# Shared rotary key columns of a two-layer trunk: from a third column tile in split float32r to float32 products in four column strips

**Trace summary.** The page is one execution under the profiler, slowest core; times in us unless marked ns, Lnnn a source line. Parts: engine busy times, 40 slices in busy tenths (PEclk is TensorE's granted clock), DMA queues, the critical chain, the costliest instruction groups (busy, mean ns, idle before and its releaser), DMA issues.

```text
span 1128.8 us, 13636 instructions
## 1 busy us (share of the span) xinstructions
PE 1115.0 (99%) x5099; PEld 896.0 (79%) x5099; DVE 560.4 (50%) x777; ACT 426.3 (38%) x668; POOL 90.0 (8%) x136
## 2 busy tenths in 40 slices
PE   8999999999999999999999999999999999999998
PEld 7777678888888888888878765688888888888887
DVE  6678877434433433242566588665433433441321
ACT  5546445323323322131445566544322322332210
POOL 6000000001001100000212000000100100100000
PEclk9999999999999999999999999999999999999999
DMA  6512213332333232233233200133232333323341
GB/s 194 195 56 75 75 55 115 99 106 94 92 94 96 90 112 94 93 94 97 70 96 86 86 21 18 56 93 110 80 109 93 93 106 99 93 93 93 89 123 50
DMA packets 83961, 103.90 MB, mean 92 GB/s; under 512 B 9547, under 2 KB 60432, under 8 KB 83792
## 3 DMA queue, kind: packets, MB, share of 16 engines
q1 hardware_dynamic: 82848, 103.04, 29.6%
q0 software_dynamic: 1056, 0.30, 0.1%
q10 hardware_dynamic: 16, 0.00, 0.0%
HBM read 101.23 MB, written 2.10 MB: 92 GB/s over the span
## 4 chain that ended last, share of the span: by engine, by line
PE 95%; DVE 4%; ACT 1%; issue 0%; ACTq 0%; DVEq 0%
PE ps L1613 29%; PE ps L1615 29%; PE ps L1614 29%; PE ps L2027 1%; PE ps L1646 1%; PE ps L2055 1%; DVE e_pT L1240 1%; DVE w_lo L1071 1%; PE ps L2042 0%; DVE tiny L1514 0%; PE ps L1749 0%; PE ps L1679 0%; DVE e_sc L1232 0%; DVE acc L1245 0%; PE ps L1664 0%
## 5 line engine op out<-in xcount | busy, mean ns | idle before, releaser
L1071 DVE TENSOR_TENSOR w_lo<-raw,w_hi 128x1024 fp32r<-128x1024 f32 (+2 forms) x194 | 227.0, 1176 | 428.0 <-ACT w_hi L663 424.8
L663 ACT ACTIVATE w_hi<-raw 128x1024 fp32r<-128x1024 f32 (+2 forms) x194 | 196.0, 1016 | 468.4 <-PE ps L1615 452.5
L1613 PE MATMUL ps<-h_hi,w_hi 128*128 128x512 f32 x928 | 365.9, 394 | 2.3 <-DVE w_lo L1071 1.2
L1615 PE MATMUL ps<-h_hi,w_lo 128*128 128x512 f32 x928 | 361.3, 389 | 0.0
L1614 PE MATMUL ps<-h_lo,w_hi 128*128 128x512 f32 x928 | 361.2, 389 | 0.0
L1613 PEld LDWEIGHTS ps<-h_hi,w_hi 128*128 128x128 f32 x928 | 174.3, 188 | 44.2 <-issue 6.8
L1614 PEld LDWEIGHTS ps<-h_lo,w_hi 128*128 128x128 f32 x928 | 174.2, 188 | 37.2 <-issue 1.7
L1615 PEld LDWEIGHTS ps<-h_hi,w_lo 128*128 128x128 f32 x928 | 174.2, 188 | 36.5
L568 POOL TENSOR_TENSOR ffn_t<-ffn_t,row_scale 128x512 f32<-128x512 f32 x40 | 50.9, 1294 | 706.1 <-ACT ffn_t L841 706.1
L1613 PE MATMUL ps<-w_hi,act_hi 128*128 128x512 f32 x176 | 68.6, 390 | 0.0
L1615 PE MATMUL ps<-w_hi,act_lo 128*128 128x512 f32 x176 | 68.5, 389 | 0.0
(11 more groups left out here) (273 smaller groups left out, 1162.5 us busy)
## 6 DMA issues: line engine op xcount, KB each, us to landing
raw<-in_w_ffn_in SPq DMA_DIRECT2D x88, 512.0 KB, 3.5
raw<-in_w_ffn_out SPq DMA_DIRECT2D x44, 512.0 KB, 3.8
raw<-in_e_w_in SPq DMA_DIRECT2D x18, 512.0 KB, 3.7
raw<-in_o_w_in SPq DMA_DIRECT2D x8, 512.0 KB, 3.6
raw<-in_o_w_out SPq DMA_DIRECT2D x8, 512.0 KB, 3.5
x_tok<-in_x SPq DMA_DIRECT2D x4, 512.0 KB, 4.5
raw<-in_e_w_out SPq DMA_DIRECT2D x8, 256.0 KB, 3.8
raw<-in_e_w_out SPq DMA_DIRECT2D x4, 512.0 KB, 4.3
```

The lines of the kernel that those rows point to most:

```text
L663: ins = act.activation(dst, src, ACT.Copy)
L1071: ins = TT(dst, src, high, ALU.subtract)
L1613: MM(dst, st_hi, mv_hi, start=start, stop=False)
L1615: return MM(dst, st_lo, mv_hi, start=False, stop=stop)
```

**Starting point.**

- time, median of 3 (lowest, highest): 1129.93 us (1129.90, 1130.76)
- the profiled execution: its own time, its span: 1130.68 us, 1128.8 us
- TensorE busy, granted clock: 1115.0 us (99%), 0.998 of full
- VectorE, ScalarE, GpSimd busy: 560.4, 426.3, 90.0 us
- chain that ended last: TensorE 95%, VectorE 4%, ScalarE 1%
- DMA: 92 GB/s, mean

**Computes.**

```python
def rmsnorm(x, g):
    y = x * lax.rsqrt(jnp.mean(x * x, axis=-1, keepdims=True) + EPS)
    return y * g

# second (odd) layer: D_MODEL 1024, SEQ 512
h = rmsnorm(x, mix_norm[layer])
z = h @ o_w_in[i]                       # 1024 x 1696
c_u, c_v, cq, ckv, kr = jnp.split(z, [512, 1024, 1408, 1664], axis=-1)   # kr: 32 columns
yc = spatial_gating(jax.nn.gelu(c_u), jax.nn.gelu(c_v), ...)
yd = latent_attention(cq, ckv, kr, ...)

# in latent_attention
q = (rmsnorm(cq, q_a_gain) @ w_uq).reshape(b, s, 8, 96)
kv = (rmsnorm(ckv, kv_a_gain) @ w_ukv).reshape(b, s, 8, 128)
k_rope = rmsnorm(kr, k_gain[64:])       # over 32 columns
k_rope = apply_rope(k_rope, cos, sin)   # [x1*cos - x2*sin, x2*cos + x1*sin], shared by all heads
```

**Modification.** The third tile is gone from loads 96 to 99, which are split 512 columns wide. GpSimd multiplies the 32 raw rotary columns of each 128-row block by the norm gain into `kr_w`. TensorE multiplies the eight blocks with the unscaled `xT` in float32, block k into the strip of 32 partitions k % 4 of one bank, in the middle of load 99. VectorE scales that bank by the token's norm; one float32 product with the constant `join` adds the four strips and lays out the 128 rows, in the middle of load 100. `join` is half of `turn` transposed times `turn`, with its columns rearranged by ScalarE. The square, the norm and the gain then read the joined bank. The transposes of the spatial weights move from behind load 101 to behind load 102. Four semaphores are merged with others.

```diff
@@ -63,8 +63,10 @@
 
 def load_width(n):
 
-    if O_CQ <= n < O_CV:
+    if O_CQ <= n < O_CKV:
         return 768
+    if O_CKV <= n < O_CV:
+        return 512
     if n in O_UQ:
         return 768
     return 1024
...
@@ -81,6 +83,10 @@
         if source is not None:
             return [source[:, 512 * k:512 * k + 512].rearrange("p (h two c) -> p h two c", h=4, two=2) for k in range(2)]
         return [split[:, 512 * k:512 * k + 512].rearrange("p (two h c) -> p h two c", h=4, two=2) for k in range(2)]
+    if O_CKV <= n < O_CV and source is not None:
+        return [source[:, 0:576].rearrange("p (k c) -> p k c", k=2)[:, :, 0:256]]
+    if O_CKV <= n < O_CV:
+        return [split[:, 0:512].rearrange("p (k c) -> p k c", k=2)]
     w = load_width(n)
     return [(split if source is None else source)[:, 0:w]]
 
...
@@ -197,6 +204,7 @@
     u_c = at("u_c", [P, 4, S], F32, R + 32 * K)
     w_sp = at("w_sp", [P, HEADS, P], F32, R + 48 * K)
     kr = at("kr", [P, 2, S], F32, R + 52 * K)
+    kr_w = at("kr_w", [P, DT, 32], F32, R + 84 * K)
     yc = at("yc", [P, 4, S], F32, h_at + 20 * K)
     o_pT = at("o_pT", [P, 2, 3, S], F32, h_at)
     yc_sq = at("yc_sq", [P, 2, S], F32, h_at + 12 * K)
...
@@ -314,8 +320,10 @@
     ckv_normed = sem("ckv_normed")
     ckv_hi_ready = sem("ckv_hi_ready")
     ckv_lo_ready = sem("ckv_lo_ready")
-    kr_normed = sem("kr_normed")
     kr_terms = sem("kr_terms")
+    join_turned = sem("join_turned")
+    join_ready = sem("join_ready")
+    kr_joined = sem("kr_joined")
     kr_added = sem("kr_added")
     kr_rotated = sem("kr_rotated")
     kr_copied = sem("kr_copied")
...
@@ -473,7 +480,7 @@
         for j in range(4):
             n = O_CKV + j
             free(n)
-            sp.dma_start(raw[:, n % 2, 0:768].rearrange("p (k n) -> p k n", k=2)[:, :, 0:288],
+            sp.dma_start(raw[:, n % 2, 0:576].rearrange("p (k n) -> p k n", k=2),
                          oin[256 * j:256 * j + 256, 1408:1696].rearrange("(k p) n -> p k n", p=P)
                          ).then_inc(raw_landed[n % 2], 16)
 
...
@@ -511,6 +518,10 @@
                 sp.dma_start(out[0, t * P:(t + 1) * P, 512 * half:512 * half + 512],
                              out_tok[:, t, 512 * half:512 * half + 512]).then_inc(out_stored, 16)
         sp.wait_ge(out_stored, 16 * 8)
+
+
+    def g_col(i, a=0, b=P):
+        return gains[a:b, i:i + 1]
 
 
     @block.gpsimd
...
@@ -578,14 +589,11 @@
         for j in range(4):
             n = O_CKV + j
             pool.wait_ge(raw_landed[n % 2], landed(n))
-            v = raw[:, n % 2, 0:768].rearrange("p (k n) -> p k n", k=2)
+            v = raw[:, n % 2, 0:576].rearrange("p (k n) -> p k n", k=2)
             for k in range(2):
-                one = v[:, k, 256:288].unsqueeze(1)
-                pool.tensor_copy(v[:, k, 320:352], v[:, k, 256:288])
-                both = v[:, k, 256:384].rearrange("p (r c) -> p r c", r=2)
-                pool.tensor_copy(both[:, :, 32:48], one[:, :, 16:32].broadcast_to([P, 2, 16]))
-                ins = pool.tensor_copy(both[:, :, 48:64], one[:, :, 0:16].broadcast_to([P, 2, 16]))
+                ins = pool.tensor_scalar(kr_w[:, 2 * j + k, :], v[:, k, 256:288], g_col(G_MIX1 + 2 * j + k), None, ALU.mult)
             ins.then_inc(kr_columns, 1)
+
         def uq_swap(j):
 
             n = O_UQ[j]
...
@@ -611,9 +619,6 @@
         uq_swap(3)
         scale_silus(1)
 
-
-    def g_col(i, a=0, b=P):
-        return gains[a:b, i:i + 1]
 
     def h_gain(rnd, ft):
         return mix0_gain[:, ft:ft + 1] if rnd == 0 else g_col({1: G_FFN0, 2: G_MIX1, 3: G_FFN1}[rnd] + ft)
...
@@ -874,10 +879,14 @@
         rms(M_MIX1, ps[:, 4, :], D)
         act.wait_ge(tok_sums, 1)
         act.activation(tiny[:, 0, 0:4], ps[:, 5, 0:4], ACT.Abs_reciprocal_sqrt, bias=eps_col[:, :], scale=1.0 / D
-                       ).then_inc(tok_first, 1)
-        act.wait_ge(tok_first, 1)
+                       ).then_inc(tok_square, 1)
+        act.wait_ge(tok_square, 1)
         act.activation(tiny[:, 5, 0:4], tiny[:, 0, 0:4], ACT.Square, scale=float((0.5 / D) ** 0.5)
                        ).then_inc(tok_square, 1)
+        act.wait_ge(join_turned, 1)
+        blocks = [t.rearrange("p (r c) -> p r c", r=2) for t in (join[:, :], ps[:, 7, 0:P])]
+        for to, of in ((slice(0, 32), slice(0, 32)), (slice(32, 48), slice(48, 64)), (slice(48, 64), slice(32, 48))):
+            act.activation(blocks[0][:, :, to], blocks[1][:, :, of], ACT.Copy, scale=0.5).then_inc(join_ready, 1)
         through(O_CQ + 3)
         for j in range(3):
             act.wait_ge(cq_scaled, j + 1)
...
@@ -893,15 +902,15 @@
         for j in range(2):
             act.wait_ge(ckv_scaled, j + 1)
             act.activation(sq[:, j, :], ckv[:, j, :], ACT.Square).then_inc(ckv_squared, 1)
-        act.wait_ge(ckv_scaled, 3)
+        act.wait_ge(kr_joined, 1)
         act.wait_ge(ckv_summed, 2)
-        act.activation(sq[:, 0, :], kr[:, 0, :], ACT.Square).then_inc(ckv_squared, 1)
+        act.activation(sq[:, 0, :], ps[:, 5, :], ACT.Square).then_inc(ckv_squared, 1)
         through(O_CV)
         rms(M_CKV, ps[:, 4, :], 256)
         for j in range(2):
             act.wait_ge(ckv_normed, j + 1)
             act.activation(ckv_hi[:, j, :], ckv[:, j, :], ACT.Copy).then_inc(ckv_hi_ready, 1)
-        rms(M_KR, ps[:, 5, :], P)
+        rms(M_KR, ps[:, 7, :], P)
         through(O_CV + 2)
         act.wait_ge(ckv_lo_ready, 2)
         for b in range(2):
...
@@ -1379,7 +1388,7 @@
 
         through(O_CQ + 1)
         rms(M_MIX1, ps[:, 4, :], D)
-        dve.wait_ge(tok_square, 1)
+        dve.wait_ge(tok_square, 2)
         STT(out=tiny[:, 5, 0:4], in0=ps[:, 5, 0:4], scalar=D * EPS, in1=tiny[:, 5, 0:4], op0=ALU.add, op1=ALU.mult
             ).then_inc(tok_step, 1)
         dve.wait_ge(tok_step, 1)
...
@@ -1397,16 +1406,16 @@
         dve.wait_ge(load_used, O_CKV + 4)
         for j in range(2):
             TT(ckv[:, j, :], ps[:, 4 + j, :], row_scale[:, :], ALU.mult).then_inc(ckv_scaled, 1)
-        TT(kr[:, 0, :], ps[:, 6, :], row_scale[:, :], ALU.mult).then_inc(ckv_scaled, 1)
+        TT(kr[:, 1, :], ps[:, 6, :], row_scale[:, :], ALU.mult).then_inc(ckv_scaled, 1)
         sum_squares(ckv_squared, ckv_summed, 2, M_CQ)
         through(O_CV)
         r = rms(M_CKV, ps[:, 4, :], 256)
         normed(ckv, G_CKV, r, 2, ckv_normed, ckv_hi, ckv_lo, ckv_hi_ready, ckv_lo_ready)
 
-        r = rms(M_KR, ps[:, 5, :], P)
+        r = rms(M_KR, ps[:, 7, :], P)
         dve.wait_ge(tables_loaded, 16)
-        STT(out=kr[:, 0, :], in0=kr[:, 0, :], scalar=g_col(G_KR), in1=r, op0=ALU.mult, op1=ALU.mult).then_inc(kr_normed, 1)
-        dve.wait_ge(kr_normed, 1)
+        STT(out=kr[:, 0, :], in0=ps[:, 5, :], scalar=g_col(G_KR), in1=r, op0=ALU.mult, op1=ALU.mult).then_inc(kr_terms, 1)
+        dve.wait_ge(kr_terms, 1)
         dve.sem_inc(rs_used, 1)
         TT(kr[:, 0, :], kr[:, 0, :], tables[:, TAB_KEY:TAB_KEY + S], ALU.mult).then_inc(kr_terms, 1)
         through(O_CV + 2)
...
@@ -1895,38 +1904,51 @@
                 for t in range(QT):
                     ins = MM(ps[:, 5, t:t + 1], acc[:, t * P:(t + 1) * P], ones[:, 0:1], start=True, stop=True)
                 ins.then_inc(tok_sums, 1)
+                MM(ps[:, 7, 0:P], turn, turn, start=True, stop=True).then_inc(join_turned, 1)
         pe.wait_ge(rs_step, M_MIX1 + 1)
         pe.wait_ge(tok_step, 1)
         def cq_mean():
             pe.wait_ge(cq_summed, 3)
             mean(M_CQ, 3, ones, acc[:, :])
 
+        def kr_parts():
+
+            pe.wait_ge(kr_columns, 4)
+            for k in range(DT):
+                g = k % 4
+                MM(ps[32 * g:32 * g + 32, 6, :], kr_w[:, k, :], xT[:, k, :], start=k < 4, stop=k >= 4)
+
         for j in range(4):
-            load(O_CKV + j, plain(384, 3), (2 * j, 2 * j + 1), H, range(4, 7), j == 0, j == 3,
-                 extra=cq_mean if j == 1 else None)
+            load(O_CKV + j, plain(256, 2), (2 * j, 2 * j + 1), H, range(4, 6), j == 0, j == 3,
+                 extra=(None, cq_mean, None, kr_parts)[j])
         pe.wait_ge(rs_step, M_CQ + 1)
         pe.wait_ge(cq_scaled, 3)
         for j in range(4):
             n = O_CV + j
             ready(n)
             for kk in range(2):
+                if (j, kk) == (0, 1):
+                    pe.wait_ge(join_ready, 3)
+                    pe.wait_ge(ckv_scaled, 3)
+                    MM(ps[:, 5, :], join[:, :], kr[:, 1, :], start=True, stop=True).then_inc(kr_joined, 1)
                 if (j, kk) == (1, 1):
-                    pe.wait_ge(ckv_scaled, 3)
                     pe.wait_ge(ckv_summed, 2)
                     mean(M_CKV, 4, ones, acc[:, :])
                     pe.wait_ge(ckv_squared, 3)
-                    mean(M_KR, 5, ones, sq[:, 0, :])
+                    mean(M_KR, 7, ones, sq[:, 0, :])
                 if (j, kk) == (3, 1):
-                    pe.wait_ge(kr_terms, 1)
+                    pe.wait_ge(kr_terms, 2)
```

(20 more changed lines are left out.)

**Predicted.** TensorE, without idle time in the projection stage, was taken as the bound. Its second half of the first value load 4.7 us late, plus 1.4 us for the clock, gave 1136.0 us, range 1132.8 to 1139.0.

**Outcome.**

| | before | after |
|---|---|---|
| median | 1129.91 us (4 runs, 1129.54 to 1130.76) | 1137.14 us (4 runs, 1136.35 to 1137.85) |
| profiled execution: its time, its span | 1130.68, 1128.8 us | 1136.35, 1134.5 us |
| TensorE busy | 1115.0 us | 1112.4 us |

What follows compares the result with a forecast made beforehand.

Steps and rivals of the forecast that it cites:

- Work saved: Projection stage, TensorE: 5.4 us of matmuls out; 2.0, 0.86 and perhaps 0.2 us of products in; gains 2.4 us.
- A smaller wait ahead of it: Mean of the query latents: TensorE arrives before its accumulator is finished and waits 1.3 us.
- Why the columns came no earlier: VectorE, behind the fourth split's DMA wait: scaled key columns still come near 589.6 us, leaving TensorE about 6 us idle.
- Nothing regained: First value load: its second half begins 4.7 us late, at 590.4 for 585.76; TensorE regains nothing behind it.
- The clock: TensorE after the idle stretch: clock may fall to its lower level; 1.4 us carried of a possible 0 to 3.
- The other side: VectorE scales columns before the fourth split's DMA lands: no stall, 1127.6 us; faster by over 0.2% given 0.09.

**Why the prediction was right.**

The forecast was 1136.0 us, slower; the time was 1137.1. The main cause is a wait of TensorE for the scaled key columns, asked for one weight load too early: it stood idle 5.58 us, and the granted clock fell to its lower level (0.50 of full, 1.2 GHz) meanwhile and stayed there until about 593 us, 3.5 us into the work. With the same arithmetic and the product that needs the columns moved one load later, the kernel took 1129.2 us. With nothing but the wait moved one load earlier in the old kernel, it took 1136.5.

- **Work saved.** The forecast: 24 float32r matmuls, 5.4 us, out; 2.0 us of strips, 0.86 us of join, 0.2 us of constant in; 2.4 us won. The strips took 1.92 us for eight products of 512 columns, against 0.86 us for one unsplit product of that kind, so the four strips do run side by side. But the whole was oversized: with the waits and the clock taken off, the stage is 1.9 us shorter and not 2.4 (the sum below). With the product one load later, VectorE scaling first and the mean of the query latents one load later, the kernel was 1.1 us faster than before the change, with one wait of 0.67 us left. The miss didn't reach the forecast time, since the columns and not the work set when the joining product starts. The Trainium skill, "TensorE: Matmul & The Clock Gate", section "The mechanism", says that matmuls in different tiles of the array overlap; the trace agrees, at 1.92 us for eight.
- **A smaller wait ahead of it.** The forecast said 1.3 us at the mean of the query latents, since TensorE gets there sooner than its accumulator; the trace has 1.47 us. The accumulator was finished 0.7 us earlier than before (571.05 for 571.77), 0.45 us of it from ahead of the stage.
- **Why the columns came no earlier.** The forecast followed them through VectorE's order to a split that waits for a DMA, whose buffer hangs on a split that ScalarE does behind the query latents. It put the end of the scaling at 589.6 us, with about 6 us of idleness ahead of the product; the trace has 589.35 (588.67 and 0.68) and 5.58. With the scaling put ahead of that split in VectorE's program and nothing else changed, it ended at 584.85 and the kernel took 1130.5 us. So the DMA and the order were the cause, not the product that makes the columns.
- **Nothing regained.** The forecast had the second half of the first value load 4.7 us late and TensorE short of nothing behind it. It began 4.8 us late (590.56 for 585.76). The constant product in the last value load and the first attention scores both came 6.4 us later than before; what is added to the 4.8 is for the most part the low clock. Work saved early in a stage can't be kept for later if the next input has a fixed time: TensorE left the key-latent loads 2.0 us earlier, and its wait was 5.58 us, against 4.40 with nothing but the wait moved one load earlier in the old kernel.
- **The clock.** The forecast carried 1.4 us of a possible 0 to 3. The trace shows 0.50 at 590 to 592 us, right behind the idle stretch, products 0.43 us apart instead of 0.23, and 1.00 again from 594 us. With the idle stretch filled with matmuls that nobody reads, the clock stayed at 1.00, the stretch behind was 1.7 us shorter and the kernel took 1135.0 us. The term was undersized by 0.3 us, and it hung on no row, as the kernel before has no idle stretch of this length: that it came so near is in part luck. The Trainium skill, "TensorE: Matmul & The Clock Gate", section "What's actually happening", has an idle TensorE fall to 1.2 GHz and return to 2.4 GHz when it has been busy. The trace agrees, at 0.50 behind 5.58 us of idleness and 1.00 from 594 us, with TensorE busy again since 589.50.
- **The other side.** The forecast named one way to be faster: VectorE scaling ahead of the DMA. That order was not the kernel's. Made by hand, with the join left where the change put it, it gave 1130.5 us and not the forecast's 1127.6. That figure had left out the forecast's own wait at the mean of the query latents (1.46 us here) and a wait of 0.67 us at the join, and took the saved work at 2.4 us for 1.9; together they make 2.6 of the 2.9 us.

The sum for the profiled executions: from the first mean of the stage (559.33 us, before 559.78) to the constant product (611.18, before 604.74) the changed kernel takes 6.9 us longer. It waits 5.58 and 1.47 us and loses 1.7 us to the clock, 8.8 us together, so its work is 1.9 us less. The other kernels bear this out: with their waits taken off, the same stretch is 1.9 us shorter than before where the joining product stands one load later (44.69 us, waits of 1.46 and 0.15), 1.9 where VectorE scales first (45.20, waits of 1.46 and 0.67) and 2.1 where all three orders are changed (43.53, a wait of 0.67), against 44.96 before. So the forecast's 2.4 was 0.3 to 0.5 us too much. About 0.2 us of that shows at the changes between float32r and float32 products: the last product ahead of the strips starts 0.32 us before them, and the second one behind them 0.34 us after the first, where products otherwise start 0.23 us apart. Where the rest lies stays open. Against the forecast's delay of 6.1 us (4.7 and 1.4) the profiled executions have 6.4 at the constant product; what is missing to the 7.2 us of the medians lies between executions.

**What to carry to other kernels.**

Before a product is moved earlier in TensorE's program, look up when its input is finished and what stands ahead of the producer in its own queue: here VectorE idled 3.7 us for a split that waited for a DMA, with the data for the columns at hand. Work taken out ahead of an input with a fixed time is no gain; it is added to the wait. The two waits of 4.40 and 5.58 us on TensorE cost 2.5 and 1.7 us for the clock on top of their own length, so a place one load later (7.9 us between the medians) was worth more than the arithmetic saved (1.9 us).

**What was not expected of the hardware.**

The cost of the clock didn't follow the length of the idle stretch, in one profiled execution of each kernel. With the wait alone moved in the old kernel, after 4.40 us idle, it was at 0.50 from 590 to 594 us and cost 2.5 us; in the changed kernel, after 5.58 us idle, it was back at 1.00 by 594 and cost 1.7. Part of this is chance from one execution to the next: the four executions with the wait alone moved lie between 1135.1 and 1137.8 us, the profiled one is the slowest, and the slower ones have the lower mean clock (0.998, 0.997, 0.995).

There is a second dip, in the attention, where no single wait exceeds about 1.6 us, and it comes and goes. In the kernel before:

```profile
680.00:682.00 2.00, 1.75 (x3) 0.84 (x3) 1.94 (x4) 2.00 (x10) 0.00 (x0) 0.56 0.00 0
682.00:684.00 2.00, 2.00 (x7) 1.21 (x5) 1.81 (x6) 0.27 (x1) 0.00 (x0) 0.59 0.00 0
```

It is there in the profiled executions of the kernel before, of the wait alone, of VectorE scaling first and of all three orders changed, and absent (1.00 throughout) in the changed kernel, the one with the late join and the filled one. From the first to the last score product it is 38.9 us with it in the kernel before and 38.2 without it in the changed one. No edit is needed for it to come or go. Three of 21 executions of the kernel before have a mean clock of 0.998, like the profiled one with the dip, and a median of 1130.7 us; the 17 at 1.000 have 1129.73. The ten executions with VectorE scaling first fall into five at 1130.91 and five at 1129.84, so their median of 1130.45 lies in a gap. That the dip in the attention makes all of these pairs is likely and not shown, as only one execution of each kernel has a profile. Kernels less than 1 us apart are better compared at one mean clock: at 1.000 it is 1129.73 us before, 1129.84 with VectorE scaling first, 1129.11 with the late join and 1128.60 with all three orders changed.
